# A depthwise convolution that runs two steps behind its gated tile instead of one

## What was changed

In step n TensorE convolves tile n - 2, and the taps on VectorE, the moving on ScalarE and the adding on GpSimd follow it. The gated tiles and the shifted copies of both sides share three buffers each, where each side had two. The last two tiles have all their taps on TensorE, where the last one had. The layer norm of the context stands one step later. The two convolutions that are left after the last step are run behind it.

```diff
-                for s in (LAT, CTX):
-                    U[s] = [sb(f"u_{s}{i}", UW[s], on=h) for i in range(2)]
-                    R[s] = [sb(f"shifted_{s}{i}", SHIFTS * RW[s], on=h) for i in range(2)]
+                U = [sb(f"u{i}", UW[LAT], on=h) for i in range(3)]
+                R = [sb(f"shifted{i}", SHIFTS * RW[LAT], on=h) for i in range(3)]
...
         def pe_groups(n):
-            return GROUPS if n == STEPS - 1 else PE_GROUPS[side_of(n)]
+            return GROUPS if n >= STEPS - 2 else PE_GROUPS[side_of(n)]
...
             def spread_u(n):
                 sp.wait_ge(glu, n + 1)
                 if m >= 2:
-                    sp.wait_ge(r_in[side][s], 64 * (m // 2))
-                sp.dma_start(u_dram[side][s][:, :], U[side][s][:, :]).then_inc(u_out, 16)
+                    sp.wait_ge(r_in[(n - 2) % 3], 64 * ((n - 2) // 3 + 1))
+                sp.dma_start(d[:, :], U[n % 3][:, 0:uw]).then_inc(u_out, 16)
                 ada_loads(ada_from[n][2])
                 sp.wait_ge(u_out, 16 * (n + 1))
-                if n >= 2:
-                    sp.wait_ge(conv_pe, n - 1)
+                if n >= 3:
+                    sp.wait_ge(conv_pe, n - 2)
...
# GpSimd, in step n
-                if n >= 2:
-                    conv_add(n - 2)
+                if n >= 3:
+                    conv_add(n - 3)
+            conv_add(STEPS - 3)
             conv_add(STEPS - 2)
             conv_add(STEPS - 1)
...
# ScalarE, in step n
-                if n >= 2:
-                    convolved(n - 2)
+                if n >= 3:
+                    convolved(n - 3)
...
-                if n == KD + 2:
+                if n == KD + 3:
                     ln_c_squares()
-                elif n == KD + 3:
+                elif n == KD + 4:
                     root(lc, 2, LN_EPS)
-                elif n == KD + 4:
+                elif n == KD + 5:
                     ln_c_silu()
+            convolved(STEPS - 3)
             convolved(STEPS - 2)
             convolved(STEPS - 1)
...
# VectorE, in step n
-                if n == KD + 2:
+                if n == KD + 3:
                     ln_first(lc)
                     in_fori((ln_centre_pair, lc))
-                elif n == KD + 3:
+                elif n == KD + 4:
                     mod_add(1)
-                elif n == KD + 4:
+                elif n == KD + 5:
                     recip(lc, 1)
                     in_fori((ln_scale_pair, lc))
-                elif n == KD + 5:
+                elif n == KD + 6:
                     in_fori((ln_lo_pair, lc))
...
-                if n:
-                    conv_taps(n - 1)
-                if 1 <= n < STEPS - 1:
-                    diag_weights(n + 1)
+                if n >= 2:
+                    conv_taps(n - 2)
+                    diag_weights(n)
+            conv_taps(STEPS - 2)
...
# TensorE, in step n
-                if n:
-                    convolve(n - 1)
+                if n >= 2:
+                    convolve(n - 2)
                 ada_products(ada_from[n][2])
...
-            extras = {KD + 2: lambda: stat_sum(lc, "conv_c"), KD + 3: ln_c_squares}
+            extras = {KD + 3: lambda: stat_sum(lc, "conv_c"), KD + 4: ln_c_squares}
...
+            convolve(STEPS - 2)
             ada_products(ADA_TAIL[0])
             convolve(STEPS - 1)
             ada_products(ADA_TAIL[1])
```

More of the change, by code:

```diff
@@ L211, in build @@
         RW = {s: N[s] + 28 for s in N}
-        V, U, R, Yb, Ghi, Glo = {}, {}, {}, {}, {}, {}
+        V, Yb, Ghi, Glo = {}, {}, {}, {}
         with ExitStack() as g:
@@ L279, in build @@
         u_out = sem("u_out")
-        r_in = {s: [sem(f"r_in_{s}{i}") for i in range(2)] for s in N}
+        r_in = [sem(f"r_in{i}") for i in range(3)]
         u_pads = sem("u_pads")
@@ L485, in spread_u @@
             def spread_u(n):
-                side, s, m = side_of(n), n % 2, n % KD
+                side, m = side_of(n), n % KD
                 uw, rw = UW[side], RW[side]
+                d = u_dram[side][n % 2]
                 sp.wait_ge(glu, n + 1)
                 if m >= 2:
-                    sp.wait_ge(r_in[side][s], 64 * (m // 2))
-                sp.dma_start(u_dram[side][s][:, :], U[side][s][:, :]).then_inc(u_out, 16)
+                    sp.wait_ge(r_in[(n - 2) % 3], 64 * ((n - 2) // 3 + 1))
+                sp.dma_start(d[:, :], U[n % 3][:, 0:uw]).then_inc(u_out, 16)
                 ada_loads(ada_from[n][2])
                 sp.wait_ge(u_out, 16 * (n + 1))
-                if n >= 2:
-                    sp.wait_ge(conv_pe, n - 1)
+                if n >= 3:
+                    sp.wait_ge(conv_pe, n - 2)
                 for i in range(SHIFTS):
-                    d = u_dram[side][s]
                     src = bass.AP(tensor=d.tensor, offset=d.offset + i, ap=[[uw, BLK32], [BLK32 * uw, SHIFTS], [1, rw]])
-                    dst = R[side][s][BLK32 * i:BLK32 * (i + 1), :].rearrange("p (j n) -> p j n", n=rw)
-                    sp.dma_start(dst, src).then_inc(r_in[side][s], 16)
+                    dst = R[n % 3][BLK32 * i:BLK32 * (i + 1), 0:SHIFTS * rw].rearrange("p (j n) -> p j n", n=rw)
+                    sp.dma_start(dst, src).then_inc(r_in[n % 3], 16)
             for b in range(CHUNK_BLOCKS):
@@ L554, in _ @@
             pool.memset(ada_row[:, :], 0.0).then_inc(row_z, 1)
[L555 to L558, removed]
+            for u in U:
+                pool.memset(u[:, 0:PADC], 0.0)
+                pool.memset(u[:, PADC + C:UW[CTX]], 0.0)
+                pool.memset(u[:, PADC + L:UW[LAT]], 0.0).then_inc(u_pads, 1)
             def lo_of(ph, it, j):
@@ L1150, in conv_taps @@
                 side, m = side_of(n), n % KD
-                w, u, b = N[side], U[side][n % 2], CONV[n % 2]
+                w, u, b = N[side], U[n % 3], CONV[n % 2]
                 cols = GROUPS * SHIFTS - DVE_TAP0
@@ L1176, in gated @@
                 side, m = side_of(n), n % KD
-                w, u = N[side], U[side][n % 2]
+                w, u = N[side], U[n % 3]
                 dve.wait_ge(sig, n + 1)
-                if n >= 2:
-                    dve.wait_ge(u_out, 16 * (n - 1))
-                    dve.wait_ge(conv_tap, taps_done(n - 1))
+                if n >= 3:
+                    dve.wait_ge(u_out, 16 * (n - 2))
+                    dve.wait_ge(conv_tap, taps_done(n - 2))
                 dve.scalar_tensor_tensor(u[:, PADC:PADC + w], bank[0][:, 0:w], vcol("cv_b_pw1", m), glu_s[:, 0:w],
@@ L1203, in _ @@
             scale_pair(in_l, 0, (0,))
-            dve.wait_ge(u_pads, 4)
+            dve.wait_ge(u_pads, 3)
             for n in range(STEPS):
@@ L1381, in convolve @@
                 pe.wait_ge(wd_rdy, n + 1)
-                pe.wait_ge(r_in[side][s], 64 * (m // 2 + 1))
+                pe.wait_ge(r_in[n % 3], 64 * (n // 3 + 1))
                 if n >= 2:
@@ L1389, in convolve @@
                         ins = pe.matmul(CONV[n % 2][BLK32 * j:BLK32 * (j + 1), 0:w], diag_w[s][:, c:c + BLK32],
-                                        R[side][s][:, j * rw + SHIFTS * g:j * rw + SHIFTS * g + w],
+                                        R[n % 3][:, j * rw + SHIFTS * g:j * rw + SHIFTS * g + w],
                                         start=(g == 0), stop=(g == groups - 1))
```

## The program it belongs to

```python
def conformer_conv(h, w_pw1, b_pw1, w_dw, b_dw, ln_g, ln_b, w_pw2, b_pw2):
    u = h @ w_pw1 + b_pw1
    a, g = jnp.split(u, 2, axis=-1)
    u = a * jax.nn.sigmoid(g)
    u = depthwise_conv(u, w_dw) + b_dw          # 31 taps along the tokens
    u = jax.nn.silu(layer_norm(u, ln_g, ln_b))
    return u @ w_pw2 + b_pw2
```

## Baseline

| what | value |
|---|---|
| median of 3 runs | 1828.53 us (1822.63 to 1831.57) |
| profiled execution, its own time | 1831.01 us |
| span of the profile | 1829.2 us |
| mean granted TensorE clock | 0.964 |
| TensorE busy | 1667.5 us (91%) |
| VectorE busy | 688.2 us (38%) |
| ScalarE busy | 750.2 us (41%) |
| GpSimd busy | 795.7 us (43%) |
| first convolution of the context, last one | from 77.4 us, from 166.1 us |
| first convolution of the latents, last one | from 180.1 us, from 318.9 us |

### Profiler output for the unedited kernel

One profiled execution on the slowest core, in us unless ns is written; L12 is line 12 of the kernel. 1 busy time (PEld: TensorE's weight loads), 2 busy tenths in 40 slices (PEclk: granted clock), 3 DMA queues, 4 the chain that ended last, 5 costly groups with the idle time before them and its releaser, 6 DMA issues.

```text
span 1829.2 us, 26320 instructions
## 1 busy us (share of the span) xinstructions
PE 1667.5 (91%) x9525; PEld 1307.7 (71%) x9525; DVE 688.2 (38%) x1283; ACT 750.2 (41%) x1142; POOL 795.7 (43%) x436
## 2 busy tenths in 40 slices
PE   5689997979899999999999799999988799999996
PEld 1566653646889988888888677777767588888884
DVE  2474786533665024433200424343350633333002
ACT  2332341644677444445322334443344444444220
POOL 0353332553668954444455433323226144444551
PEclk9799998989999999999999899999999799999998
DMA  8566786646555643322332111121203133233321
GB/s 303 182 208 213 237 261 199 231 148 230 150 161 168 201 127 92 97 87 92 95 95 87 48 35 42 40 61 60 64 24 93 37 100 93 92 92 88 94 83 46
DMA packets 70797, 222.10 MB, mean 121 GB/s; under 512 B 7872, under 2 KB 15552, under 8 KB 70464
## 3 DMA queue, kind: packets, MB, share of 16 engines
q1 hardware_dynamic: 69568, 217.29, 38.0%
q10 hardware_dynamic: 1152, 3.75, 0.5%
HBM read 215.51 MB, written 5.51 MB: 121 GB/s over the span
## 4 chain that ended last, share of the span: by engine, by line
PE 74%; issue 8%; DVE 7%; DMA 4%; ACT 3%; POOL 2%; DVEq 1%; SPq 0%; ACTq 0%; POOLq 0%
PE bank L1419 22%; PE bank L1420 21%; PE bank L1421 21%; POOL w_lo L564 2%; PE bank L1363 2%; DMA w_raw<-in_cv_w_pw 2%; PE bank L1389 2%; DVE bank L1158 1%; DVE probs L1316 1%; DMA ada_raw<-in_mod_w 1%; PE bank L1554 1%; PE bank L1434 1%; PE bank L1683 1%; PE bank L1694 1%; PE bank L1532 1%
## 5 line engine op out<-in xcount | busy, mean ns | idle before, releaser
L564 POOL TENSOR_TENSOR w_lo<-w_raw,w_hi 128x1024 fp32r<-128x1024 f32 (+1 forms) x284 | 669.9, 2366 | 842.5 <-ACT w_hi L710 842.1
L1419 PE MATMUL bank<-h_hi_lat,w_hi 128*128 128x512 f32 x1056 | 424.2, 402 | 12.5 <-DVE u_lat L1182 5.3
L1420 PE MATMUL bank<-h_lo_lat,w_hi 128*128 128x512 f32 x1056 | 419.9, 398 | 0.0
L1421 PE MATMUL bank<-h_hi_lat,w_lo 128*128 128x512 f32 x1056 | 419.7, 397 | 0.0
L710 ACT ACTIVATE w_hi<-w_raw 128x1024 fp32r<-128x1024 f32 (+1 forms) x284 | 295.2, 1039 | 280.0 <-PE bank L1421 133.3
L1419 PEld LDWEIGHTS bank<-h_hi_lat,w_hi 128*128 128x128 f32 x1056 | 199.8, 189 | 76.7 <-issue 22.4
L1421 PEld LDWEIGHTS bank<-h_hi_lat,w_lo 128*128 128x128 f32 x1056 | 200.0, 189 | 48.4
L1420 PEld LDWEIGHTS bank<-h_lo_lat,w_hi 128*128 128x128 f32 x1056 | 200.1, 190 | 46.5
L1419 PE MATMUL bank<-h_hi_ctx,w_hi 128*128 128x256 f32 x672 | 196.1, 292 | 23.1 <-POOL w_lo L564 9.9
L1420 PE MATMUL bank<-h_lo_ctx,w_hi 128*128 128x256 f32 x672 | 191.7, 285 | 0.0
L1421 PE MATMUL bank<-h_hi_ctx,w_lo 128*128 128x256 f32 x672 | 191.4, 285 | 0.0
(11 more groups left out here) (174 smaller groups left out, 2248.7 us busy)
## 6 DMA issues: line engine op xcount, KB each, us to landing
w_raw<-in_ffn_w_up SPq DMA_DIRECT2D x132, 512.0 KB, 3.6
ada_raw<-in_mod_w SPq DMA_DIRECT2D x96, 512.0 KB, 5.3
w_raw<-in_cv_w_pw SPq DMA_DIRECT2D x48, 512.0 KB, 6.2
w_raw<-in_ffn_w_down SPq DMA_DIRECT2D x48, 448.0 KB, 3.3
w_raw<-in_ffn_w_down SPq DMA_DIRECT2D x24, 512.0 KB, 3.5
w_raw<-in_na_w_qkv SPq DMA_DIRECT2D x24, 512.0 KB, 5.8
shifted_lat<-u_lat SPq DMA_DIRECT2D x32, 270.0 KB, 7.2
shifted_ctx<-u_ctx SPq DMA_DIRECT2D x32, 142.0 KB, 2.9
```

The lines of the kernel that those rows point to most:

```text
L564: pool.tensor_tensor(wlo[s][:, 0:kt * P], raw[s][:, 0:kt * P], whi[s][:, 0:kt * P].bitcast(F32), ALU.subtract).then_inc(w_lo, 1)
L1419: pe.matmul(b, whi[s][:, w], hi[:, a], start=(first and k == 0), stop=False)
L1420: pe.matmul(b, whi[s][:, w], lo[:, a], start=False, stop=False)
L1421: ins = pe.matmul(b, wlo[s][:, w], hi[:, a], start=False, stop=(last and k == kts - 1))
```

## On the chip

Slower: a run takes 0.6% more time than it did.

The changed kernel took 1839.05 us, median of 8 runs (1835.23 to 1843.84), against 1829.18 us for the kernel before (8 runs): 9.9 us more, ratio 1.006 with a 95% interval of 1.0042 to 1.0078. It is slower, by about half a per cent. The forecast was 1825 us, within 1816 to 1831.

A forecast was written before the change was run, and what follows sets the result against it. It took the context steps to be bound by the weight transfer and sigmoid, and the latent steps to have TensorE nearly filled. Terms of -1.5 + 0.7 - 2.1, about -3 us, gave 1825 us, between 1816 and 1831.

The forecast's parts named there:

- The layer-norm work only moves one step later.: Latent steps: the context's layer norm on VectorE was taken to move one step later, with no cost of its own.
- The context steps, forecast to gain 1 to 2 us: Eight context steps: weight transfer and sigmoid, not the convolution, carry the chain of waits; gain 1 to 2 us.
- The 11.1 us that the convolution waited for its copies: Context steps: TensorE's idle time before its convolution, 11.1 us in all, expected to be mostly slack.
- The tail, forecast at 0.7 us longer: At the end: tile 13's taps and the last diagonal weights take 13.3 us, 0.7 us more than the old gap.
- 2.1 us given back by a fuller engine: Last convolution: 9.28 us before, 7.14 us at the pace of the one before it; may give 2.1 us back.
- the 13.3 us forecast: Tail: tile 13's taps on VectorE, 11.3 us, then the last tile's diagonal weights, about 2.0 us.
- TensorE gained 16 taps and VectorE lost 15: Taps moved between engines: VectorE loses one tile's taps, 11.3 us; TensorE gains 16 taps, 3.57 us.

## Afterwards

### Why the prediction was wrong

**The main cause.** The change made the kernel 9.9 us slower (1839.05 against 1829.18 us) chiefly because it put the SiLU of the context's layer norm directly ahead of ScalarE's copy of the modulation rows, and TensorE stood idle for 7.8 us, in one wait that the kernel before does not have in this stage, until that copy had freed a PSUM bank. Convolving two steps behind delays the context's sum by one step, and so its layer norm; the copy of the rows is tied to the count of modulation blocks and stayed where it was. With the copy moved ahead of the SiLU the changed kernel took 1829.38 us, 9.7 us less, level with the kernel before. With the fourth chunk in a PSUM bank of its own, ScalarE's order left alone, about 7.4 us came back: that kernel stood 2.5 us above the kernel before, where the changed kernel stood 9.9 us above it. The same edit in the kernel before changed nothing that can be measured (ratio 0.9992, 0.998 to 1.0003).

In single profiles, the step from tile 13 to 14, which holds the wait, fell from 24.4 to 18.3 us with the copy moved. The time from the last gated tile to the end of the last convolution fell as well, from 26.1 (305.01 to 331.12) to 23.3 us (295.84 to 319.16). But 2.2 us of that are six tiny instructions on VectorE, the derived gains (L1041), which took 2.90 us in the one profile and 0.68 us in the other; that these follow from the wait is not shown. So the wait itself is worth some 6 us in the profiles, and 7 to 10 us by the medians.

A rival is that VectorE sets these steps, since the late layer norm also brought its 7.7 us of rounding into the step from tile 14 to 15. That step did grow, from 16.3 us before to 21.3 us. But it is as long with the copy moved (21.4 us) and with the fourth chunk in another bank (21.9 us), in kernels that are level with the kernel before or 2.5 us above it; there the step from tile 13 to 14 is shorter than before instead, 18.3 and 18.6 us against 21.8.

**"The layer-norm work only moves one step later."** This sentence of the prediction is the step that failed. The late layer norm was put at nothing, for it gives no engine more work. The runs showed 7 to 10 us in its place. What should have been asked is what stands next to it on each engine in the new step. ScalarE runs in program order: four table loads and the SiLUs ran from 262.76 to 271.6 us, the copy waited behind them, and TensorE waited behind the copy. In the kernel before, the SiLU ended at 250.4 us and the copy began at 258.35 us, so the two had 8 us between them, less than the 17 to 20 us that the latent steps took there; so one step more of lag was bound to put the SiLU in the copy's way.

The Trainium skill ("ScalarE: Activation LUTs", What ACT_TABLE_LOAD costs) gives about 1283 ns for a load and about 1380 ns for a drain with it, 2.66 us a switch. The trace agrees on the load (1.28 us) and shows no drain of that size: the SiLU at 264.06 us starts 0.02 us after the load that began at 262.76 ends. So a load and its two SiLUs took 2.2 us here.

**The context steps, forecast to gain 1 to 2 us.** The reading of the wait was right, the term was not. The 11.1 us that the convolution waited for its copies were slack, as predicted: the wait fell to 0.0, and the products' wait for the gated tile rose from 4.7 to 18.2 us, while ScalarE waited ahead of its rounding of the weights as before (49.3 us against 45.5). But slack on TensorE was not free. Without the late convolution TensorE stood idle in one piece for 9.5 us in step 1 and 3.2 us in step 5; the granted clock in the products behind was 0.72 and 0.65, a mean over stretches at 1.2 and 2.4 GHz, and these took 7.7 and 8.5 us where the same products behind a filled gap took 5.9 and 6.1 us. With six such gaps filled by matmuls whose results nobody uses, the changed kernel took 1834.27 us, 4.8 us less. In the kernel before, the clock had its price too: in step 1 the convolution stood behind 4.15 us of idleness and took 5.27 us at 0.50, where later ones of that size took 2.80 us. Filling the gaps of the kernel before was not tried, so how much of the 4.8 us the change brought in is not shown. Single profiles say several us: from the first gated tile of the context to the first of the latents, the changed kernel and the two that mended only the row wait took 102.0, 99.9 and 102.7 us, and the three kernels with one step of lag 98.0, 93.4 and 98.2 us. So the forecast gain of 1 to 2 us did not come; what the runs show is a loss there.

The Trainium skill ("Advanced Engine Details and Errata", Clock Domains) says that the array's clock is gated to 1.2 GHz when it is idle; the trace agrees, with 0.69 granted as the mean of the 9.5 us gap.

**The tail, forecast at 0.7 us longer, with 2.1 us given back by a fuller engine.** The first part held: the last convolution was bound by tile 13's taps and the diagonal weights, as the prediction said, and these took 12.95 us (308.77 to 321.72), near the 13.3 us forecast. From the last gated tile to the last convolution it was 16.8 us after (305.01 to 321.78) against 15.4 before; the slow derived gains stand in these 16.8 us, and in the four experiments with the longer lag, where they took 0.7 us, it was 14.5 to 14.6 us. The second part did not come: the last convolution still waited 7.8 us, and took 9.34 us at a granted clock of 0.75, no less than the 9.28 us before. With the fourth chunk in another bank it waited 2.9 us and took 7.07 us at 1.00, so the 2.1 us are there to be had, but not in the kernel as changed.

**What held.** TensorE gained 16 taps and VectorE lost 15, 9.4 us of busy time less; what either is worth by itself was not tried. A gain of the lag itself in the latent steps is not shown: without the row wait, tile 8 to the end took 152.1, 152.8 and 154.4 us, against 155.1 us before and 151.2 us in the kernel before with the fourth chunk in another bank. With the row wait moved and the gaps filled, the changed kernel took 1826.95 us, ratio 0.9993 (0.9972 to 1.0013): even then the longer lag buys nothing that can be measured, for most of the wait it takes away was slack.

**What stays open.** In the kernel before, with one step of lag, the layer norm moved one step later made a wait of 5.7 us for the rows, but cost only 2.1 us (0 to 6.2). In its profile the steps from tile 13 to 15 took 45.5 us, as in the changed kernel (45.7 us), against 38.1 us before; its context steps were the shortest of the three kernels with that lag. Why its median lies so little above that of the kernel before was not found, so the size of the loss is shown for the changed kernel alone.

### What to carry to other kernels

When a pipeline gets one more step of lag, everything that hangs on its last result moves as well; list for each engine, step by step, what the moved work then stands in front of, above all short copies that free a buffer for another engine. An idle gap that is off the critical path can still be worth keeping short on TensorE: work that arrives late in it can keep the products behind it at full clock, though it may pay for that itself.

### What the hardware showed that was not expected

Taking away a late piece of TensorE's work slowed the next piece: products of the same shape and number took 5.9 us behind a filled gap, 7.7 us behind 9.5 us of idleness, and 8.5 us behind 3.2 us. How long the gap was does not tell it alone: in the kernel before, a gap of 3.17 us in step 3 (98.38 to 101.55 us) left the granted clock at 1.00, in the gap and behind it.

Six multiplications of 128x8 on VectorE, the derived gains, took 0.55 us before (at 296.17 us) and 2.90 us after. Two of them lasted 1417 and 1254 ns while the median is 152. They fell together with two of GpSimd's instructions, the first of which, a subtraction, took 2.92 us where the mean of the stage is 2.43; the lines are from the changed kernel's view of L1041 and from GpSimd's timeline. The last line is of the kernel before, where GpSimd's instruction had ended (at 295.89 us) before the gains began:

```profile
L1041 DVE SCALAR_TENSOR_TENSOR derived<-modulation,vectors x6: 151/152/1417, 305.9 to 308.7; 128x8 f32<-128x8 f32 x6
```

```profile
304.42 2.92 POOL L563 TENSOR_TENSOR w_lo<-w_raw,w_hi 128x1024 fp32r<-128x1024 f32 x1 [1.38 <-ACT w_hi L710]
307.30 1.29 POOL L589 TENSOR_TENSOR feature_sum_lat<-feature_sum_lat,v_lat 128x512 f32<-128x512 f32 x1
```

```profile
L1040 DVE SCALAR_TENSOR_TENSOR derived<-modulation,vectors x6: 159/160/167, 296.2 to 296.6; 128x8 f32<-128x8 f32 x6
```

The Trainium skill ("SBUF — State Buffer", SBUF: two separate sides) says that VectorE with two SBUF inputs and a GpSimd instruction that reads SBUF lock a shared pair of ports against each other for a whole instruction. The traces agree. In the changed kernel the two long instructions end at 307.36 and 308.61 us, 0.02 us behind the ends of GpSimd's two (307.34 and 308.59). In the six kernels of the experiments the longest of the six gains took between 297 and 1956 ns, and each time GpSimd was in an instruction when the gains began; with the fourth chunk in another bank, for one, the longest took 301 ns from 300.61 us, to 300.91, and GpSimd's instruction ended at 300.89. In the kernel before, where GpSimd was idle, none took longer than 167 ns.
